# Norm weights as rows, squares ahead of evictions, and squares and taps at other slots in a decoder layer on eight cores

## What was changed

- norm_g and mem_norm_g are loaded as one row each (grow, 8 KB). PE spreads each row over 128 partitions by four f32 products with a row of ones (into pmm's four banks), and DVE copies the banks into the weight tiles: those of norm_g ahead of all scales, those of mem_norm_g behind the scales of tiles 0 and 1. The two loads of 1 MB are gone, and ident is loaded behind the first x tile.
- The slots N of tiles 0 to 3 stand ahead of the first T.
- Tiles 2 and 3 are transposed into the banks of pmm, and no longer wait for the evictions of tiles 0 and 1. The second half of tile 3 is evicted on ACT, and the first products wait for it only behind k = 7.
- The second gates a take taps 6 to 15 in three pieces instead of 6 to 21 in six; taps 16 to 21 run in the block behind them.
- In chunk 0, the squares of chunk 1 stand at the slots K of heads 3 to 6 instead of the slots V, and their sum at head 7 instead of head 4.

```diff
--- before.py
+++ after.py
@@ -1,4 +1,6 @@
 from contextlib import ExitStack
+
+import itertools
 
 import numpy as np
 import ml_dtypes
@@ -119,7 +121,7 @@
                 out.append(("FN", j - 1))
         elif slot[0] == "V":
             _, i, cg, part = slot
-            if part == 7 and cg in (0, 2) and n + 1 < NCH:
+            if part == 7 and cg in (0, 2) and 1 <= n and n + 1 < NCH:
                 out.append(("SQ", 8 * (n + 1) + 2 * i + cg // 2))
             if n >= 3 and n % 2 == 1:
                 g = (n - 3) // 2
@@ -137,7 +139,9 @@
                 out.append(("Z",))
             if (h, part) == (3, 7):
                 out.append(("FA",))
-            if (h, part) == (4, 7) and n + 1 < NCH:
+            if n == 0 and 3 <= h <= 6 and part in (1, 5):
+                out.append(("SQ", 8 + 2 * (h - 3) + part // 5))
+            if (h, part) == ((4, 7) if n > 0 else (7, 3)) and n + 1 < NCH:
                 out.append(("RS", n + 1))
     while u < nt:
         out.append(("T", u))
@@ -283,6 +287,8 @@
             xb = [at(f"xb_{i}", [128, D], F32, A_WV + 8192 * i) for i in range(4)]
             g_rep = at("grep_1", [128, D], F32, A_X0 + 8192)
             mg_rep = at("mgrep_1", [128, D], F32, A_WK + 20480)
+
+            grow = [at("grow_1", [128, D], F32, A_XP), at("mgrow_1", [128, D], F32, A_V + 8256)]
             hb = [at(f"hb_{i}", [128, D], BF16, A_X1 + 4096 * i) for i in range(4)]
             acc = at("acc_1", [128, 4, 1024], F32, A_X1)
             ycT = at("ycT_1", [128, 4, 1024], BF16, A_X1)
@@ -315,6 +321,16 @@
             pSm = [ps(p2, f"pSm_{i}", [128, 512], F32) for i in range(2)]
 
             pTt = [pT, [pSm[i][:].bitcast(BF16).rearrange("p (a b) -> p a b", b=128) for i in range(2)]]
+
+            def tbank(t, half):
+
+                if t in (2, 3):
+                    return pmo[2 * (t - 2) + half][:].bitcast(BF16).rearrange("p (a b) -> p a b", b=128)
+                return pTt[t % 2][half]
+
+            def on_scalar(t, half):
+                return t % 2 == 0 or (t, half) == (3, 1)
+
             uflat = uext[:].rearrange("p c j t -> p (c j t)")
             d_xb = [sem(f"d_xb{i}") for i in range(4)]
             d_convw, d_wpw, d_grep, d_mg, d_ident = sem("d_convw"), sem("d_wpw"), sem("d_grep"), sem("d_mg"), sem("d_ident")
@@ -327,6 +343,7 @@
             s_omm, s_oevA, s_oevV = sem("s_omm"), sem("s_oevA"), sem("s_oevV")
             s_cv, s_lsq, s_ls, s_lv, s_lrt = sem("s_cv"), sem("s_lsq"), sem("s_ls"), sem("s_lv"), sem("s_lrt")
             s_u2, s_mvone = sem("s_u2"), sem("s_mvone")
+            s_gbm, s_gbe = sem("s_gbm"), sem("s_gbe")
             s_ms, s_mex, s_mpv, s_mrec, s_ym = sem("s_ms"), sem("s_mex"), sem("s_mpv"), sem("s_mrec"), sem("s_ym")
 
             NTL = 12
@@ -348,7 +365,9 @@
 
             def tr_evac(t, half):
 
-                return (s_trA if t % 2 == 0 else s_trV), (t // 2) * 2 + half + 1
+                act = on_scalar(t, half)
+                n = sum(on_scalar(*v) == act for v in itertools.product(range(NTL), range(2)) if v <= (t, half))
+                return (s_trA if act else s_trV), n
 
 
             groups = WGROUPS
@@ -375,7 +394,7 @@
                         for qc in range(3 if kind in "ab" else 2):
                             put(kind, wi, ct, qc)
 
-            oslots += [("N", 0), ("N", 1), ("T", 0), ("N", 2), ("N", 3), ("T", 1), ("T", 2), ("T", 3), ("N", 4), ("N", 5)]
+            oslots += [("N", 0), ("N", 1), ("N", 2), ("N", 3), ("T", 0), ("T", 1), ("T", 2), ("T", 3), ("N", 4), ("N", 5)]
 
 
 
@@ -414,7 +433,7 @@
                     if t == 1:
                         oslots.append(("FV", fv))
                         fv += 1
-            oslots += [("T", 10), ("T", 11), ("CV", 22, 110)]
+            oslots += [("T", 10), ("T", 11), ("CV", 16, 110)]
             for wi in range(4, 16):
                 kind = groups[wi][0]
                 n0 = len(oslots)
@@ -530,12 +549,11 @@
                     if t >= 4:
                         e.wait_ge(s_h, t - 3)
                     if t == 0:
+                        e.dma_start(out=grow[0][0:1, :], in_=g_rep_d[0:1, :]).then_inc(d_grep, 16)
+                        e.dma_start(out=grow[1][0:1, :], in_=mg_rep_d[0:1, :]).then_inc(d_mg, 16)
+                    if t == 1:
                         e.dma_start(out=ident[:], in_=ident_d).then_inc(d_ident, 16)
                     e.dma_start(out=xb[t % 4][:], in_=tile_src(t)).then_inc(d_xb[t % 4], 16)
-                    if t == 0:
-                        e.dma_start(out=g_rep[:], in_=g_rep_d).then_inc(d_grep, 16)
-                    if t == 7:
-                        e.dma_start(out=mg_rep[:], in_=mg_rep_d).then_inc(d_mg, 16)
                 e.dma_start(out=convw[:], in_=convw_d).then_inc(d_convw, 16)
                 e.dma_start(out=convp[:], in_=convp_d).then_inc(d_convw, 16)
                 e.dma_start(out=g_col[:], in_=g_col_d).then_inc(d_gcol, 16)
@@ -584,6 +602,13 @@
                     load(wi)
 
             def p2_tensor(e):
+                e.wait_ge(s_cst, 1)
+                for b in range(2):
+                    e.wait_ge((d_grep, d_mg)[b], 16)
+                    for n in range(4):
+                        if b == 1:
+                            e.wait_ge(s_gbe, n + 1)
+                        e.matmul(out=pmo[n][:], lhsT=ones_f[0:1, :], rhs=grow[b][0:1, n * 512:(n + 1) * 512], start=True, stop=True).then_inc(s_gbm, 1)
                 for slot in oslots:
                     if slot[0] == "T":
                         t = slot[1]
@@ -591,11 +616,13 @@
                             e.wait_ge(d_ident, 16)
                         e.wait_ge(s_h, t + 1)
                         for half in range(2):
-                            if t > 1:
-                                e.wait_ge(*tr_evac(t - 2, half))
+                            if t in (2, 3):
+                                e.wait_ge(s_gbe, 8)
+                            elif t > 3:
+                                e.wait_ge(*tr_evac(t - 4 if t < 6 else t - 2, half))
                             for kk in range(8):
                                 k = half * 8 + kk
-                                inst = e.transpose(out=pTt[t % 2][half][:, kk, :], in_=hb[t % 4][:, k * 128:(k + 1) * 128], identity=ident[:])
+                                inst = e.transpose(out=tbank(t, half)[:, kk, :], in_=hb[t % 4][:, k * 128:(k + 1) * 128], identity=ident[:])
                             inst.then_inc(s_tr, 1)
                     elif slot[0] == "MS":
                         a = slot[1]
@@ -639,9 +666,11 @@
                                 e.wait_ge(d_w[t], 16 * wfill[wi])
                         if mi >= 4:
                             e.wait_ge(*ev_of[mi - 4])
+                        elif mi == 0:
+                            e.wait_ge(s_gbe, 8)
                         if kind == "b" and qc < 2:
                             e.wait_ge(*tr_evac(4 * qc + 2, 1))
-                            e.wait_ge(*tr_evac(4 * qc + 3, 1))
+                            e.wait_ge(*tr_evac(4 * qc + 3, 0))
                         if kind == "b" and qc == 2:
                             e.wait_ge(*tr_evac(8, 1))
                             e.wait_ge(*tr_evac(9, 1))
@@ -668,6 +697,8 @@
                                                 start=(ci == 0), stop=(ci == 3))
                         else:
                             for k in range(16):
+                                if kind == "b" and qc < 2 and k == 8:
+                                    e.wait_ge(*tr_evac(4 * qc + 3, 1))
                                 if kind in MOVING and first_use and k == 8:
                                     e.wait_ge(d_w[1], 16 * wfill[wi])
                                 if kind in ("fg", "mg"):
@@ -697,10 +728,10 @@
                         e.activation(out=s_[:, 1:2], in_=s_[:, 0:1], func=AF.Sqrt, bias=cst[:, 0:1], scale=1.0 / D).then_inc(s_rt, 1)
                     elif slot[0] == "T":
                         t = slot[1]
-                        if t % 2 == 0:
-                            for half in range(2):
+                        for half in range(2):
+                            if on_scalar(t, half):
                                 e.wait_ge(s_tr, 2 * t + half + 1)
-                                e.copy(out=tile_dst(t, half), in_=pTt[0][half][:]).then_inc(s_trA, 1)
+                                e.copy(out=tile_dst(t, half), in_=tbank(t, half)[:]).then_inc(s_trA, 1)
                     elif slot[0] == "MS":
                         a = slot[1]
                         for mt in range(2):
@@ -793,7 +824,12 @@
                 e.memset(cst[:, 0:1], EPS).then_inc(s_cst, 1)
                 e.memset(cst[:, 1:2], 1.0).then_inc(s_cst, 1)
                 e.memset(mv[:], 1.0).then_inc(s_mvone, 1)
-                e.wait_ge(d_grep, 16)
+                def spread(b, n):
+                    e.wait_ge(s_gbm, 4 * b + n + 1)
```

(19 more changed lines are left out.)

## The program it belongs to

```python
def reference(x, mem, norm_g, mem_norm_g, w_in, b_f, conv_w, conv_b, conv_ln_g,
              conv_ln_b, w_conv_pw, w_mem_kv, w_out, final_g):
    h = rmsnorm(x, norm_g)                       # (8192, 2048)
    cv_a, cv_b, cv_gate, fq, fk, fv, f_logit, fox_gate, mq, mem_gate = split(h @ w_in)
    u = causal_depthwise_conv(cv_a * sigmoid(cv_b), conv_w, conv_b)      # 31 taps
    u = silu(layernorm(u, conv_ln_g, conv_ln_b))
    y_conv = (u @ w_conv_pw) * silu(cv_gate)     # 512 channels
    logf = log_sigmoid(f_logit + b_f)
    y_fox = fox_attention(fq, fk, fv, logf) * silu(fox_gate)   # 8 heads of 128, causal
    mk, mv = split(rmsnorm(mem, mem_norm_g) @ w_mem_kv)        # 256 memory tokens
    y_mem = memory_attention(mq, mk, mv) * silu(mem_gate)      # 4 heads of 128
    x = x + concat(y_conv, y_fox, y_mem) @ w_out
    return rmsnorm(x, final_g)
```

## Where the time went without the edit

| what | value |
|---|---|
| time, median of 3 | 1644.82 us (1643.03 to 1646.23) |
| profiled execution, its own time | 1647.14 us |
| its span, slowest core (4) | 1645.6 us |
| spans of the cores | 1636.0 to 1645.6 us |
| PE busy | 1581.6 us (96%) |
| DVE busy | 755.3 us (46%) |
| ACT busy | 933.7 us (57%) |
| chain that ended last: PE | 83% |
| the same: DMA | 7% |
| granted TensorE clock, mean of the cores | 0.996 to 0.999 |

### One profiled run, no edit

How to read it: one execution, slowest core, us unless ns; L and a number is a source line. 1 busy time by engine, 2 the same in 40 slices (tenths; PEclk the granted TensorE clock), 3 DMA queues, 4 the chain that set the end, 5 groups by cost and what they waited for, 6 DMA issues and landing times.

```text
span 1645.6 us, 32819 instructions; the slowest of 8 cores (1636.0 to 1645.6 us)
## 1 busy us (share of the span) xinstructions
PE 1581.6 (96%) x10829; PEld 963.8 (59%) x10968; DVE 755.3 (46%) x1818; ACT 933.7 (57%) x1861; POOL 65.0 (4%) x101
## 2 busy tenths in 40 slices
PE   3899999999999999999999999999999999999997
PEld 2465885455656565656565656566565665665443
DVE  4379996722334444334333433343343433343444
ACT  4633333551877777777676867665564654632432
POOL 1010100030000000000000000000000000001000
PEclk9999999999999999999999999999999999999999
DMA  9998985685505051506060615235162451739442
GB/s 246 243 177 185 199 181 93 125 231 127 139 24 129 27 120 42 128 28 135 27 142 14 159 24 133 47 116 116 40 157 42 118 116 49 143 60 205 174 141 90
DMA packets 51856, 192.97 MB, mean 117 GB/s; under 512 B 8048, under 2 KB 12784, under 8 KB 44144
## 3 DMA queue, kind: packets, MB, share of 16 engines
q0 software_dynamic: 13792, 65.54, 25.5%
q1 hardware_dynamic: 33312, 120.59, 23.4%
q10 hardware_dynamic: 4592, 4.72, 0.8%
HBM read 243.79 MB, written 12.58 MB: 156 GB/s over the span
## 4 chain that ended last, share of the span: by engine, by line
PE 83%; DMA 7%; issue 3%; DVE 3%; ACT 3%; another core or an unknown queue 0%; POOL 0%; DVEq 0%; ACTq 0%; SPq 0%; POOLq 0%
PE pm L1070 24%; PE pm L1056 22%; PE pO L1104 8%; PE pmm L680 8%; PE pS L1091 7%; PE pm L1122 6%; PE pmm L674 5%; DMA xp<-x_all 4%; DMA wv<-w_out 2%; DVE acc L809 1%; DMA xb<-x_own 1%; ACT xp L262 1%; ACT P L1188 1%; PE pmm L683 0%; PE pmm L678 0%
## 5 line engine op out<-in xcount | busy, mean ns | idle before, releaser
L1056 PE MATMUL pm<-wv,xT 128*128 128x384 bf16 (+1 forms) x3072 | 515.6, 310 | 0.3
L1070 PE MATMUL pm<-xT,wk 128*128 128x512 bf16 x1979 | 494.6, 379 | 3.7
L1185 ACT ACTIVATE P<-pS,bdg,rstd 128x128 bf16<-128x128 f32 x512 | 233.1, 456 | 289.5 <-PE pS L1091 191.6
L1056 PEld LDWEIGHTS pm<-wv,xT 128*128 128x128 bf16 x3072 | 285.6, 98 | 117.0
L1070 PEld LDWEIGHTS pm<-xT,wk 128*128 128x128 bf16 x2048 | 184.6, 98 | 148.4
L1188 ACT ACTIVATE P<-pS,bnd,rstd 128x384 bf16<-128x384 f32 (+2 forms) x448 | 264.2, 590 | 0.0
L1104 PEld LDWEIGHTS pO<-V,P 128*128 128x128 bf16 x2304 | 189.4, 98 | 121.7 <-issue 7.4
L1104 PE MATMUL pO<-V,P 128*128 128x129 bf16 x2304 | 256.9, 221 | 2.7 <-DVE P L1283 0.7
L1091 PE MATMUL pS<-qT,KT 128*128 128x384 bf16 (+3 forms) x732 | 236.6, 323 | 4.3 <-ACT P L1188 3.3
L1191 ACT ACTIVATE P<-pS,bnd,rstd 128x384 bf16<-128x384 f32 (+2 forms) x256 | 169.9, 671 | 91.0 <-PE pS L1091 77.6
L1222 DVE CAST KT<-pm 128x512 bf16<-128x512 f32 x128 | 88.4, 691 | 234.8 <-PE pm L1070 232.4
(11 more groups left out here) (141 smaller groups left out, 862.7 us busy)
## 6 DMA issues: line engine op xcount, KB each, us to landing
xp<-x_all SPq DMA_DIRECT2D x128, 512.0 KB, 4.9
xT<-x_t POOLq DMA_DIRECT2D x32, 1024.0 KB, 13.0
wb<-w_pack POOLq DMA_DIRECT2D x44, 512.0 KB, 15.6
xp<-w_in SPq DMA_DIRECT2D x32, 512.0 KB, 7.8
xb<-x_own SPq DMA_DIRECT2D x8, 1024.0 KB, 14.8
xo<-x_own SPq DMA_DIRECT2D x8, 1024.0 KB, 6.2
out<-obuf SPq DMA_DIRECT2D x15, 512.0 KB, 2.7
wv<-w_out POOLq DMA_DIRECT2D x8, 512.0 KB, 21.2
```

Of the source, the lines that this page charges most:

```text
L1056: inst = e.matmul(out=pm[gi % 2][:, 0:w], lhsT=x_[:, k, i * 128:(i + 1) * 128], rhs=wv[:, k, c0:c0 + w], start=(k == 0), stop=(k == 15))
L1070: inst = e.matmul(out=pm[gi % 2][:], lhsT=wk[:, k, h * 128:(h + 1) * 128], rhs=x_[:, k, :], start=(k == 0), stop=(k == 15))
L1185: inst = e.activation(out=P[t % NPB][:, 0:128], in_=pS[t % 2][:, 0:128], func=AF.Exp, bias=bdg[c % 2][:, kt, h:h + 1], scale=r_)
```

## Expected

It took DMA and the chain behind it to bound the first 36 us where the change acts, then PE. 5 + 2.3 + 1.8 = 9.1 us, less 1 us for DVE: 1644.8 - 8.1 = 1636.7 us, range 1632 to 1642.

## On the chip

Faster: a run takes 0.51% less time than it did.

The changed kernel took 1636.67 us (median of 6 runs, 1631.84 to 1638.77), the kernel before beside it 1643.89 us (6 runs, 1643.03 to 1646.23): a ratio of 0.9949, 95% interval 0.9936 to 0.9963, so between 6 and 10.5 us less. The profiled execution was the fastest of those six (1631.84 us), so what its trace shows (1630.3 us of span against 1645.6) is more than the medians' difference. In a second comparison the same kernel took 1633.13 us against 1644.91, ratio 0.9929 (0.9914 to 0.9944). All times are medians of executions in which no die ran at a lowered clock; with one, single executions took 1679 to 1946 us.

What follows compares the result with a forecast made beforehand.

Steps and rivals of the forecast that it cites:

- the sum of the forecast: Whole kernel: three gains of 5, 2.3 and 1.8 us, 9.1 us, less 1 us for DVE, so 8.1 us.
- Opening: Start of the kernel: first product 5.5 us earlier, counted as 5 us, from smaller weight loads and reordered squares and evictions.
- One 1 MB load less: Opening loads: at 248 GB/s, dropping the load ahead of the x tiles brings the fourth tile about 4.2 us forward.
- That the f32 products and their copies stay off the path: Opening: four f32 products take about 7.8 us; first weight tile ready at an estimated 12.5 us, off tile 3's path.
- What the banks and the split eviction were to do: Opening, tile 3: its last two evictions, 0.69 us each, go to two engines, the second needed only behind eight products.
- That weights and x share a full DMA: Opening: DMA is full until 60 us, so 5 us are counted; the second 1 MB load falling away pays for that.
- Gates: PE's 3.3 us of waits for DVE's gate products: with six taps fewer 1 us is left, so 2.3 us return.
- The other half of that step: The taps taken from ahead of the gate products, 1.28 us each, move to where DVE idles from 240 us on.
- The 1 us taken off for what DVE would give back: DVE, full from 100 to 240 us, gives back 1 us of the summed 9.1 us gain.
- First chunk: Chunk 0: PE waits 1.8 us for the decay's logarithm behind squares; with the squares behind it, 1.8 us return.
- The feared other side: Later squares make chunk 1 wait 3 us for its norm; part of the strongest adverse case, 1647 us in all.

## Looking back

### Why the prediction was right, and which of its terms were not

The main cause of the gain is that PE, busy 96% of the time before, lost its holes at three places, and with them falls of its clock that stood behind two of them (on six of eight cores behind the wait in the first chunk, on three at the opening). Run alone, in the mean of eight cores, the changes to the opening (the norm weights as rows, the four squares first, tiles 2 and 3 in pmm's banks; below "the opening alone") brought the first V product of the attention 4.1 us forward, the six taps fewer between the gate products ("the gates alone") 3.8 us, and the squares of chunk 1 put behind the logarithm of chunk 0 shortened the stretch from the first to the last V product by 3.7 us; together 11.6 us. Their ratios multiply to 0.9932, where the whole change measured 0.9949 (0.9936 to 0.9963) and, in a second comparison, 0.9929 (0.9914 to 0.9944). The forecast was 1636.7 us, and the median came to 1636.67. That agreement is closer than the terms deserve, and its closeness is luck: the sum of the forecast was 8.1 us, the traces show 14 to 14.5, and the medians of the two comparisons differ from the kernel before by 7.2 and by 11.8 us. Executions of the changed kernel differ by 7 us (1631.84 to 1638.77), so the median of six hides what the steps missed.

**Opening, forecast 5 us, measured 4.1 alone.** The direction was right and the size was near, but a step was mis-sized. One 1 MB load less was to bring the fourth x tile about 4.2 us forward, and the first product 5.5 us. The queue that waits for this tile went on at 25.7 us before and at 22.8 after, 2.9 us earlier, and the first product came 3.3 us earlier with the opening alone and 3.8 and 4.0 in the two executions of the whole change. Little of the 2.9 us reached the first scales: with the opening alone the first x tile landed at 12.2 us instead of 8.8, and the first scale ended at 18.7 instead of 18.9. On core 4 the wait for the weight, which had ended at 16.65 us, was thus replaced by a wait for x and ACT. That the f32 products and their copies stay off the path held: norm_g's tile was ready at 10.9 us, forecast 12.5, and the x tile landed at 13.2 on that core.

With only the weights loaded as rows the kernel took 1647.66 us against 1648.58 (ratio 0.9995, 0.9984 to 1.0006), no gain that can be measured; the first product came 1.0 us earlier. The rest came from the order of the squares and the banks: the whole change with the two big weight loads put back had its first product 2.2 us earlier than before, with the rows instead of them 4.0. What the banks and the split eviction were to do held: from the end of the fourth tile's scale to the first product it takes 2.3 us instead of 3.65. That weights and x share a full DMA was a reason to count 5 us and not 5.5. The Trainium skill, page DMA: Bandwidth & Descriptors, section Issuing engines are not separate DMA queues, says that loads issued by different engines run on the same 16 DMA engines and interleave; the trace agrees as far as it goes, with a DMA share of 1.01 from 36 to 60 us before and 1.02 after, under loads from two engines.

**A wait that the forecast did not name.** ACT scales pieces of w_in between evictions, and where a piece had not landed PE waited for the memory keys' eviction: 1.4 us in the mean before, 1.6 with the gates alone, 0.9 with the rows alone, 0.4 with the opening alone, 0.2 and 0.5 in the two executions of the whole change. It shrank with the 2 MB less and the earlier start, and is part of the opening's 4.1 us.

**Gates, forecast 2.3 us, measured 3.8.** The forecast took PE's 3.3 us of waits for the gate products and left 1 us of them standing with six taps fewer; this is the step that failed. Nothing was left: the three waits of 1.0 to 1.3 us went whole, since with no tap between them four gate products take 1.95 us in a row, and 0.5 us of stopping and starting went with them. The other half of that step held: the taps could move because DVE had idled 4.85 us in the mean at the first product with the memory's values, and with the gates alone 1.14 us of that was left, on three cores nothing. The 1 us taken off for what DVE would give back was not given back. In the two executions of the changed kernel that idle time is 0.04 and 0.2 us, so there is next to none left to use.

**First chunk, forecast 1.8 us, measured 3.7 alone.** The step took the wait alone for its price, and from one core. The mean wait was 2.1 us (1.0 to 3.0), and behind it the granted clock fell to half, the lower of its two levels, 1.2 against 2.4 GHz, on six cores of eight. On core 5 it was 0.57 over 4 us, with 12 products on record where 20 fit. Eight products of 0.216 us (3.45 us for 16) are 1.7 us lost, on six of eight cores 1.3 us in the mean; 2.1 and 1.3 are 3.4 of the 3.7 us. The Trainium skill, page TensorE: Matmul & The Clock Gate, section Terms, prices time under throttle at that time times one minus the ratio of the clocks; a mean of 0.57 over 4 us is 3.4 us at half, and by that rule 1.7 us: the trace agrees. The feared other side, that chunk 1 would wait for its norm, didn't come: the last square ended at 394.5 us, and the next V product stood at 400.5.

With the squares left where they were, the changes to the opening alone already shortened the stretch from the first to the last V product by 3.1 us: the wait was 1.3 us in the mean there, and the clock fell behind it on two cores. The whole change has 4.0 and 4.2 us in this stretch. So the 3.7 us are what the squares bring by themselves; what they add to the other two changes was not run, and by these points it is nearer 1 us.

**What stays open.** Why the first x tile lands 3 to 4 us later once the weight's load behind it is gone wasn't tried; that load, two small loads ahead of the tile and the place of the small load of ident changed together. What spreads the changed kernel's executions over 7 us stays open too. One loss that comes and goes is seen: in three profiled executions that share this opening, 4 of 24 cores waited 2.7 to 3.6 us for the scale of tile 6, had a granted clock of 0.83 behind it, and reached fg some 5 us after the others. But in both executions that had such cores the slowest core was another one (1640.8 and 1632.2 us of span), so this did not set their time.

### What to carry to other kernels

Price a hole of a busy PE with the granted clock of the stretch behind it, on all cores: here waits of 2.1 us in the mean cost 3.7. Work that only moves on one engine costs nothing as long as that engine has a wait further on that the others' gain can use up; read that wait where the work lands (4.85 us here, for a gain of 3.8 us from 7.7 us of taps moved), and stop when it is used. Two changes that shorten the same wait are not worth the sum of what each brings alone. A load taken off the front of a full queue is worth what the chain behind it can use: of 1 MB less, at 248 GB/s some 4 us, 2.9 us reached the fourth tile in the changed kernel, and with the loads changed alone 1 us the first product; the rest needed the work of the engine that came next put in order too.

### What the runs showed of the hardware

- The granted clock does not fall after every wait of the same length. With a wait of 1.4 us or more for the logarithm, it fell behind it on 18 of 24 cores (the four kernels that have this wait); with a wait of 1.1 us or less, on none of 8. Among the 24, it fell at a wait of 1.7 us and did not at one of 2.6. At tile 6 of the opening it fell at all four waits of 2.7 to 3.6 us, and on none of the 20 cores whose waits there were up to 1.9 us; in the kernel before, with waits of 1.64 us and less there, it fell on three of eight.
- An f32 product with one row of weights and 512 columns took about 1.8 us at the opening: four of them, from 2.96 us on, took 7.16 us. Two f32 products with 128 rows of weights took 1.95 us at 290 us, so one took about half as long there. The granted clock reads 1.00 in both stretches, so it doesn't show what makes the difference. The row itself had landed by 2.96 us.
- A tile of 1 MB can land later when less is loaded: 12.5 us against 8.8, the mean of eight cores, once a load of 1 MB behind it was replaced by two loads of 8 KB ahead of it. Which of the two does it was not tried.
